# One-core hybrid decoder layer: the first two products of four pairs open the front, and attention's side work is dealt in steps of three matmuls

## Chip, cores and metric

The kernel runs on one core of a Trainium2 chip. The metric is device time in microseconds (us) of one execution; lower is better. PE is the matmul engine (TensorE), DVE is VectorE, ACT is ScalarE, POOL is GpSimd, SP is SyncE, which here only issues DMAs, in order.

## The reference, cut to what matters

A decoder layer on 1024 tokens of width 1024, all in float32. The change touches the first part alone, up to `y_fox` before its output projection:

```python
h = rmsnorm(x, norm_mix_g)
proj = h @ w_in                              # 1024 x 1024 by 1024 x 4104
u_pool, q, k, v, f_logit, g_logit = split(proj)   # 512 | 512 | 512 | 512 | 8 | 2048
y_pool = pool_mixer(u_pool, pool_w, pool_scale) @ w_pool_out
# pool_mixer: trailing means over 2, 4, 8, 16 tokens minus the token, in 4 groups
# of 128 channels, then a 128 x 128 map (pool_w) and a scale per channel
y_fox = forgetting_attention(q, k, v, f_logit + b_forget) @ w_fox_out
# 8 heads of 64; causal softmax of q k / 8 + c[t] - c[s], c = cumsum(log_sigmoid(f))
gates = sigmoid(g_logit + b_gate); g_pool, g_fox = gates[:, :1024], gates[:, 1024:]
x = x + (g_pool * y_pool + g_fox * y_fox) @ w_out
# then cross attention to 256 memory tokens, a SwiGLU FFN and a last rmsnorm
```

## The kernel before

**Precision.** Every float32 operand is split into a high part (ACT copies it to the reduced type that PE takes) and a low part (DVE subtracts the high part from the operand). A product of two operands is then three matmuls, `mm3` at L1857 to L1859: low by high, high by high, high by low. Such a group of three on 512 columns is called a step below.

**Front.** `x` is loaded in eight tiles of 128 tokens, normalised, and multiplied by `w_in` two column blocks of 128 at a time: 16 *pairs* (the columns of the gates, the pool mixer's input, v, q, k). One pair is a two-by-two block product (tokens in two halves, the 1024 inputs in two halves, two column blocks), done with seven products P1 to P7 instead of eight, by a Strassen-Winograd scheme. A product is four steps, 12 matmuls. Its token operands B11, B21, B22, T3, T1, T2, T4 are the same for all pairs; they are made once, in 28 *units* of four transposes each (`front_unit_of`), whose high and low halves ACT and DVE take from PSUM (`front_unit_hi`, `front_unit_lo`). Units 0 to 7 make B11 and B21, units 8 to 27 the others; `UNITS_AFTER` says behind which product each stands, `UNITS_FOR` which must be finished before a product. The differences behind T1, T2, T4 (`tok_f`) and T3 (in `x_t` itself) are GpSimd's, as are the four differences of weight blocks of each pair (`front_sum`, `s_sum`), which P7, P6, P3 and P5 use. P1, P2 and P4 use raw blocks of the weights (`raw_f` for even pairs, `w_raw` for odd).

`STAGE` is the order of the products on PE, and ACT and DVE walk it as well: behind product n they take PSUM to SBUF (ACT copies `p1_t`, `u2_t`, `u3_t`; DVE adds, in `front_evict`), split the units named for n, and split the weights of product n+4 (`LEAD1`; ring of six, `front_hi_of` and `front_lo_of`). Before the change the front opens with P1, P2 of pairs 0 and 1, then the rest of pair 0, then the rest of pair 1. Within pair 1, 32 matmuls of the forget logits are put in (`forget_products`, L1922). The chain to the logarithm of their sigmoid (`log_sigmoid`) is cut into pieces that DVE does behind products named in `LOG_AT`; one piece is a reciprocal of 8x1024 (L1357). Its running sum is stored as `negc_dram` and read back, broadcast over 128 partitions, one 512 KB DMA for each head (`negc`, L769, on GpSimd's queue). Four products of the last pair (P7, P4, P5, P3) are deferred into attention.

**Attention.** 32 units u (four head pairs by eight tiles of 128 queries). For unit u, PE computes the scores of both heads (L2045, L2046, causal mask added by L2048); DVE subtracts `negc` and finds the maximum in one custom instruction (L1523, "bias" below); ACT takes exp (L1043); DVE takes a reciprocal of the sum (L1534) and multiplies (L1536). Within the turn of unit u+1, PE transposes these probabilities in groups of four to eight tiles (`transposed`, L2012), ACT and DVE copy them to SBUF, and PE multiplies by v (L2065). Between these stands side work, `beside(u, part)`, in two parts a unit:

- units 0 to 3: one of the four deferred products each, two steps a part;
- units 4 to 11: one of eight steps of the pool map each (PSUM bank 7; ACT and DVE take it as `d_hi`, `d_lo`);
- units 12 to 27: one of 16 groups of the pool output projection each, two steps a part. All groups use bank 7; DVE multiplies a finished group by its gate (`pool_gated`, L1505, `za`), and the next group waits for that (`za_done`);
- units 28 to 31: none.

After attention come `fox_group`s (the output projection of attention), the rest of the mixer, cross attention and the FFN; the change leaves them alone, except for counts in semaphores and for when the second half of the gates (`gf`) is loaded.

## Time and profile before

| | |
|---|---|
| time, median of 3 runs | 1552.71 us (1552.63 to 1554.48) |
| the profiled execution's own time | 1553.15 us |
| its span | 1551.3 us |
| busy PE, DVE, ACT, POOL in the span | 1454.3, 1019.5, 618.6, 483.9 us |
| front, first product to the last one before attention | 20.7 to 368.7 us |
| attention's 32 units | 368.7 to 584.3 us |

The profile is of one execution; its time is 0.4 us above the median of the runs. Matmuls overlap in the pipeline of PE, so the spacing of their starts is what a stream of them costs. "PEclk" is the clock that was granted to PE, as a share of its full speed.

### The profile page before, as it was taken

The numbers are of one execution on the slowest core, as the hardware profiler recorded it, in microseconds if no ns is written. First come the engines' busy times: TensorE is split into PE (matmuls) and PEld (weight loads), VectorE is DVE, ScalarE is ACT, GpSimd is POOL, SyncE is SP. The second block draws the span as 40 slices with busy tenths as digits, with TensorE's granted clock in tenths as the row PEclk, the third lists the DMA queues.
The fourth block names the chain that finished last, engine by engine and source line by source line (L and its number), as shares of the span: only waits on it lengthen the run. The fifth ranks groups of instructions, "written<-read, shape, count | busy, mean of one in ns | idle before, by whom it ended". The sixth has DMA issues, their size and how long they took to land.

```text
span 1551.3 us, 19160 instructions
## 1 busy us (share of the span) xinstructions
PE 1454.3 (94%) x7132; PEld 1196.3 (77%) x7132; DVE 1019.5 (66%) x1422; ACT 618.6 (40%) x1146; POOL 483.9 (31%) x381
## 2 busy tenths in 40 slices
...
GB/s 177 48 69 103 82 111 106 69 99 95 126 82 123 76 143 28 217 41 82 95 55 27 109 53 76 109 111 108 94 119 115 102 102 127 317 262 95 107 97 129
DMA packets 100461, 166.22 MB, mean 107 GB/s; under 512 B 6921, under 2 KB 58633, under 8 KB 98961
## 3 DMA queue, kind: packets, MB, share of 16 engines
...
## 4 chain that ended last, share of the span: by engine, by line
PE 82%; DVE 7%; POOL 3%; issue 3%; ACT 2%; DMA 2%; SPq 0%; POOLq 0%; DVEq 0%; ACTq 0%
PE ps L1857 25%; PE ps L1858 24%; PE ps L1859 24%; PE ps L2065 2%; PE ps L2012 2%; DVE t_lo L1273 1%; PE ps L2045 1%; DVE s_lo L1273 1%; PE ps L2046 1%; DMA x_t<-in_x 1%; POOL w_lo L713 1%; POOL rstd L705 1%; PE ps L1922 0%; DMA negc<-negc_dram 0%; DVE f_d L1357 0%
## 5 line engine op out<-in xcount | busy, mean ns | idle before, releaser
L1857 PE MATMUL ps<-t_lo,s_hi 128*128 128x512 f32 x308 | 120.6, 392 | 4.0 <-DVE t_lo L1273 3.4
L1859 PE MATMUL ps<-t_hi,s_lo 128*128 128x512 f32 x308 | 119.9, 389 | 0.0
L1858 PE MATMUL ps<-t_hi,s_hi 128*128 128x512 f32 x308 | 119.9, 389 | 0.0
L1857 PE MATMUL ps<-h_lo_T,w_hi 128*128 128x512 f32 x256 | 102.9, 402 | 8.5 <-issue 6.5
L1858 PE MATMUL ps<-h_hi_T,w_hi 128*128 128x512 f32 x256 | 101.8, 398 | 0.0
L1859 PE MATMUL ps<-h_hi_T,w_lo 128*128 128x512 f32 x256 | 101.6, 397 | 0.0
L1204 ACT ACTIVATE s_hi<-w_raw 128x512 fp32r<-128x512 f32 x77 | 48.7, 632 | 129.6 <-PE ps L1859 110.6
L1273 DVE TENSOR_TENSOR s_lo<-w_raw,s_hi 128x512 fp32r<-128x512 f32 x77 | 65.4, 849 | 51.4 <-ACT s_hi L1204 51.4
L1220 ACT ACTIVATE p_sb<-ps 128x512 f32<-128x512 f32 x22 | 13.1, 598 | 185.9 <-PE ps L1859 185.9
L1857 PE MATMUL ps<-h_lo_B,w_hi 128*128 128x512 f32 x192 | 78.3, 408 | 5.5 <-DVE w_lo L1273 5.5
L1857 PE MATMUL ps<-hf_lo_T,w_hi 128*128 128x512 f32 x212 | 82.5, 389 | 0.0
L1858 PE MATMUL ps<-hf_hi_T,w_hi 128*128 128x512 f32 x212 | 82.5, 389 | 0.0
L1859 PE MATMUL ps<-hf_hi_T,w_lo 128*128 128x512 f32 x212 | 82.5, 389 | 0.0
L1858 PE MATMUL ps<-h_hi_B,w_hi 128*128 128x512 f32 x192 | 77.3, 403 | 0.0
L1859 PE MATMUL ps<-h_hi_B,w_lo 128*128 128x512 f32 x192 | 77.1, 401 | 0.0
L881 ACT ACTIVATE w_hi<-w_raw 128x1024 fp32r<-128x1024 f32 (+1 forms) x33 | 34.4, 1044 | 100.4 <-PE ps L1859 95.1
L1273 DVE TENSOR_TENSOR w_lo<-s_sum,w_hi 128x512 fp32r<-128x512 f32 x64 | 46.1, 723 | 40.4 <-ACT w_hi L914 39.9
L1857 PEld LDWEIGHTS ps<-t_lo,s_hi 128*128 128x128 f32 x308 | 57.8, 188 | 19.2 <-issue 7.5
L1273 DVE TENSOR_TENSOR t_lo<-wq_B,t_hi 128x512 fp32r<-128x512 f32 x77 | 72.4, 940 | 0.0
L1857 PE MATMUL ps<-hf_lo_B,w_hi 128*128 128x512 f32 x164 | 66.0, 403 | 5.6 <-DVE hf_lo_B L1273 5.6
L1259 DVE TENSOR_TENSOR w_lo<-w_raw,w_hi 128x1024 fp32r<-128x1024 f32 (+1 forms) x29 | 35.0, 1205 | 50.8 <-ACT w_hi L881 48.8
L1273 DVE TENSOR_TENSOR w_lo<-w_raw,w_hi 128x512 fp32r<-128x512 f32 x45 | 51.0, 1135 | 26.1 <-ACT w_hi L914 26.1
...
## 6 DMA issues: line engine op xcount, KB each, us to landing
...
```

The lines of the kernel that those rows point to most:

```text
L705: nc.gpsimd.tensor_tensor(rstd[:, n:n + 1], ms[:, n:n + 1], minus_half[:], ALU.pow).then_inc(rstd_ready, 1)
L713: nc.gpsimd.tensor_tensor(w_lo[n % SLOTS][:], w_raw[n % RAWS][:], w_hi[n % SLOTS][:].bitcast(FP32), ALU.subtract).then_inc(lo_ready, 1)
L881: nc.scalar.activation(w_hi[n % SLOTS][:, 0:w], w_raw[n % RAWS][:, 0:w], ACT.Copy).then_inc(hi_ready, 1)
L1204: nc.scalar.activation(s2_hi[n % SLOTS2][:], s_raw(n % SLOTS2), ACT.Copy).then_inc(s_split_hi, 1)
L1259: nc.vector.tensor_tensor(w_lo[n % SLOTS][:, 0:w], w_raw[n % RAWS][:, 0:w], w_hi[n % SLOTS][:, 0:w].bitcast(FP32), ALU.subtract).then_inc( ...
L1273: nc.vector.tensor_tensor(out, a, hi.bitcast(FP32), ALU.subtract).then_inc(done, 1)
L1857: nc.tensor.matmul(dst, w_h, x_l, start=start, stop=False, skip_group_check=onto)
L1858: nc.tensor.matmul(dst, w_h, x_h, start=False, stop=False, skip_group_check=onto)
L1859: return nc.tensor.matmul(dst, w_l, x_h, start=False, stop=stop, skip_group_check=onto)
L2012: last = nc.tensor.transpose(ps[:, 4 + g % 2, tile_of(j - j0)], prob[v % 2][:, a, tile_of(j)], ident[:])
L2045: nc.tensor.matmul(dst, q1a[:, tile_of(i)], k1a[:, keys], start=True, stop=False)
L2065: last = nc.tensor.matmul(ps[a * DH:(a + 1) * DH, 6, 0:P], v_sb[:, j, hc:hc + DH], prob_t[:, a, tile_of(j)], start=j == 0, stop=j == v % T)
```

## The change

**Order of the front.** P1 and P2 of pairs 0 to 3 come first (eight products, `EARLY` = 4), then the rest of pairs 0 and 1 mixed, then the rest of pairs 2 and 3. The token units move with `UNITS_AFTER`. To make this possible the first column block of pairs 0 and 1 is loaded first, the first blocks of pairs 2 and 3 are loaded into tiles of their own (`e_raw`), the second blocks follow, and the first results of four pairs have a place of their own (`c_first`). PSUM banks are dealt anew (`front_bank`). GpSimd's differences of weights come later in its order, and the four differences behind T3 go to DVE (`token_less`). `SPLITS_IN` says behind which product which weights are split; from product 14 on it is n+4 as before.

**Forget chain.** It begins behind the third product of pair 2 instead of the first, and its reciprocal is cut into four of 8x256.

**Attention.** `values(u-2)` replaces the value product one unit late. The side work is a list of 88 steps (16 of the deferred products, 8 of the pool map, 64 of the output groups), and part p of unit u does the steps from `FILL[2u+p]` on: one a part in units 0 to 11, then 2, 1, 2, 1, 2 in turn up to unit 31. The pool map's steps use banks 3, 7 and 1 in turn. DVE gates an output group in the part that `GATED_IN` names. Two of the first three `negc` broadcasts no longer wait for the last split of the front.

```diff
-STAGE = ([(0, P1), (0, P2), (1, P1), (1, P2)] + [(0, q) for q in (P3, P5, P6, P7, P4)]
-         + [(1, q) for q in (P3, P6, P5, P7, P4)]
-         + [(g, q) for g in range(2, LAST_PAIR) for q in STEADY] + [(LAST_PAIR, q) for q in (P1, P2, P6)])
+EARLY = 4
+STAGE = ([(g, q) for g in range(EARLY) for q in (P1, P2)]
+         + [(0, P3), (0, P5), (0, P6), (0, P7), (1, P3), (1, P5), (0, P4), (1, P6), (1, P7), (1, P4)]
+         + [(g, q) for g in (2, 3) for q in (P3, P5, P6, P7, P4)]
+         + [(g, q) for g in range(EARLY, LAST_PAIR) for q in STEADY] + [(LAST_PAIR, q) for q in (P1, P2, P6)])
 DEFER = (P7, P4, P5, P3)
...
-UNITS_AFTER = {0: (8, 9), 1: (10, 11), 2: (12, 13), 3: (14, 15), 4: (16, 17), 5: (18, 19), 6: (20, 21, 22, 23), 7: (24, 25, 26, 27)}
-UNITS_FOR = {P1: 8, P2: 8, P3: 13, P5: 16, P6: 20, P7: 24, P4: 28}
-SPLIT_AT = {2: 0, 6: 1, 9: 2, 13: 3, 17: 4, 21: 5, 25: 6, 29: 7}
+UNITS_AFTER = {2: (8, 9), 3: (10, 11), 4: (12, 13), 5: (14, 15), 7: (16, 17), 8: (18, 19), 9: (20, 21, 22, 23),
+               12: (24, 25), 13: (26, 27)}
+UNITS_FOR = {(0, P1): 7, (0, P2): 8, (0, P3): 12, (0, P5): 16, (0, P6): 20, (0, P7): 24, (0, P4): 28}
+SPLITS_IN = {0: (3,), 2: (4, 5), 3: (6,), 4: (7,), 5: (8,), 6: (9,), 7: (10, 11), 9: (12,), 10: (13, 14), 11: (15,), 12: (16,), 13: (17,)}
+SPLIT_AT = {5: 0, 9: 1, 11: 2, 13: 3, 18: 4, 23: 5, 28: 6, 32: 7}
+FILL = [0]
+for part in range(8 * T):
+    FILL.append(FILL[-1] + (1 if part < 24 else (2, 1, 2, 1, 2)[(part - 24) % 5]))
+GATED_IN = {part: v for part in range(24, 8 * T) for v in range(16) if FILL[part] <= 24 + 4 * v + 3 < FILL[part + 1]}
+MIX_BANK = (3, 7, 1)
+
+
+def summed_at(g, q):
+
+    return {P2: ("C11",), P6 if g < EARLY else P5: ("U4", "C12"), P7: ("C22",), P4: ("C21",)}.get(q, ())
+
+
+def splits_in(n):
+
+    return SPLITS_IN.get(n, (n + LEAD1,) if 14 <= n < N_FRONT - LEAD1 else ())
 
 
...
+    if g < EARLY:
+        return {P2: 4 + g % 2, P3: 4 + 2 * (g % 2), P5: 5 + 2 * (g % 2), P4: 4 + 2 * (g % 2)}.get(q, g)
...
-            load_front(0)
+            for g in range(2):
+                load_first(g, 0)
             for t in range(4, T):
                 sp.dma_start(x_t[t][:], x2[tile_of(t), :]).then_inc(x_loaded[t], 16)
-            load_front(1)
+            for g in range(2):
+                load_early(g + 2)
+            for g in range(2):
+                load_first(g, 1)
             sp.wait_ge(ss_ready, T)
...
-                front_sum(0, t - 4)
                 rstd_of(t)
             for t in range(4):
                 pool.wait_ge(xn_ready, 4 + t + 1)
                 nc.gpsimd.tensor_tensor(tok_f[:, t, :], x_t[4 + t][:, 0:HALF], x_t[t][:, 0:HALF], ALU.subtract).then_inc(t_sum, 1)
             nc.gpsimd.memset(f_w[:, :, HEADS:F_ROWS].bitcast(FP32), 0.0).then_inc(consts_set, 1)
+            for i in range(4):
+                front_sum(0, i)
             for t in range(4):
                 pool.wait_ge(unit_done, 12 + t + 1)
                 nc.gpsimd.tensor_tensor(tok_f[:, t, :], x_t[4 + t][:, HALF:], tok_f[:, t, :], ALU.subtract).then_inc(t_sum, 1)
-            for t in range(4):
-                nc.gpsimd.tensor_tensor(x_t[4 + t][:, 0:HALF], x_t[4 + t][:, HALF:], x_t[4 + t][:, 0:HALF], ALU.subtract).then_inc(t_sum, 1)
+            for i in range(4):
+                front_sum(1, i)
             for t in range(4):
                 pool.wait_ge(unit_done, 16 + t + 1)
                 nc.gpsimd.tensor_tensor(tok_f[:, t, :], tok_f[:, t, :], x_t[t][:, HALF:], ALU.subtract).then_inc(t_sum, 1)
-            for g in range(1, NF):
+            for g in range(2, NF):
...
-            pool.wait_ge(op_lo, N_FRONT)
+            pool.wait_ge(op_lo, NTH1[LAST_PAIR - 1, P4] + 1)
             for h in range(HEADS):
+                if h == 2:
+                    pool.wait_ge(op_lo, N_FRONT)
...
+                if 2 <= part < 6:
+                    quarter = slice((part - 2) * 2 * P, (part - 1) * 2 * P)
+                    fstep(nc.vector.reciprocal(f_d[:, quarter], f_b[:, quarter]))
...
+            def token_less(t):
+
+                dve.wait_ge(t_sum, t + 1)
+                nc.vector.tensor_tensor(x_t[4 + t][:, 0:HALF], x_t[4 + t][:, HALF:], x_t[4 + t][:, 0:HALF],
+                                        ALU.subtract).then_inc(t3_ready, 1)
...
+            def fill(f):
+
+                if f < 16:
+                    d, k = divmod(f, 4)
+                    if k == 0:
+                        pe.wait_ge(op_lo, N_STAGE + d + 1)
+                        if d:
+                            pe.wait_ge(def_ev, d)
+                    front_product(N_STAGE + d, 7, k, k + 1)
+                elif f < 24:
+                    m = f - 16
+                    g, h = divmod(m, 2)
+                    pe.wait_ge(lo_ready, C_PW + 1)
+                    pe.wait_ge(d_lo_ready, g + 1)
+                    if m < 3:
+                        pe.wait_ge(def_ev, 4)
+                    else:
+                        pe.wait_ge(mix_lo, m - 2)
+                    last = mm3(ps[:, MIX_BANK[m % 3], :], w_hi[C_PW % SLOTS][:, tile_of(g)], w_lo[C_PW % SLOTS][:, tile_of(g)],
+                               d_hi[:, g, half_of(h)], d_lo[:, g, half_of(h)], True, True)
+                    last.then_inc(mix_done if m < 7 else w_used, 1)
+                else:
+                    v, k = divmod(f - 24, 4)
                     c, h = divmod(v, 2)
                     n = C_PO + c // 2
+                    if k == 0:
                         pe.wait_ge(lo_ready, n + 1)
                         if v == 0:
                             pe.wait_ge(mix_lo, 2 * NG)
                         else:
                             pe.wait_ge(za_done, v)
+                    w = slice(2 * P * k + (c % 2) * P, 2 * P * k + (c % 2 + 1) * P)
+                    last = mm3(ps[:, 7, :], w_hi[n % SLOTS][:, w], w_lo[n % SLOTS][:, w],
+                               d_hi[:, k, half_of(h)], d_lo[:, k, half_of(h)], k == 0, k == 3)
+                    if k == 3:
                         last.then_inc(po_done if v % 4 < 3 else w_used, 1)
+
+            def beside(u, part):
+                for f in range(FILL[2 * u + part], FILL[2 * u + part + 1]):
+                    fill(f)
+
+            def values(v):
+
+                pe.wait_ge(pt_act, 2 * v + 2)
+                if v >= 4:
+                    pe.wait_ge(pt_dve, groups_before(v + 1) - 2 * (v + 1))
+                if v:
+                    pe.wait_ge(pv_copied, v)
+                for j in range(v % T + 1):
+                    for a in range(2):
+                        hc = (2 * (v // T) + a) * DH
+                        last = nc.tensor.matmul(ps[a * DH:(a + 1) * DH, 6, 0:P], v_sb[:, j, hc:hc + DH],
+                                                prob_t[:, a, tile_of(j)], start=j == 0, stop=j == v % T)
+                last.then_inc(pv_done, 1)
...
-                    beside(0, 1)
                 v = u - 1
                 groups = list(enumerate(groups_of(v % T))) if u else []
                 if u and i == 0:
-
+                    values(u - 2)
                     pe.wait_ge(prob_ready, 2 * u)
                     transposed(v, groups[:2])
                 if u < PAIRS * T:
                     pe.wait_ge(qk_lo, 8 * p + 8)
                     if p == 1:
                         pe.wait_ge(q2_zeroed, 4)
+                    if u == 12:
+                        pe.wait_ge(mix_lo, 2 * NG)
                     for a in range(2):
                         if u:
                             pe.wait_ge(sc_biased, 2 * (u - 1) + a + 1)
@@ -2048,23 +2179,16 @@
                                 last = nc.tensor.matmul(dst[:, (n - 1) * P:], ident_r[:], mask_r[:], start=False, stop=True)
                         last.then_inc(sc_done, 1)
                 if i:
+                    if u >= 2:
+                        values(u - 2)
                     pe.wait_ge(prob_ready, 2 * u)
                     transposed(v, groups[:2])
-                if u:
+                if u and u < PAIRS * T:
                     beside(u, 0)
-                    transposed(v, groups[2:])
+                transposed(v, groups[2:])
+                if u < PAIRS * T:
                     beside(u, 1)
-                    pe.wait_ge(pt_act, 2 * u)
-                    if v >= 4:
-                        pe.wait_ge(pt_dve, groups_before(u) - 2 * u)
-                    if v:
-                        pe.wait_ge(pv_copied, v)
-                    for j in range(v % T + 1):
-                        for a in range(2):
-                            hc = (2 * (v // T) + a) * DH
-                            last = nc.tensor.matmul(ps[a * DH:(a + 1) * DH, 6, 0:P], v_sb[:, j, hc:hc + DH],
-                                                    prob_t[:, a, tile_of(j)], start=j == 0, stop=j == v % T)
-                    last.then_inc(pv_done, 1)
+            values(PAIRS * T - 1)
```

Two places where the order of instructions shows what moves; each row is one kind of instruction of an engine in program order, with its line, its output and inputs and their shape (L1273 of before is L1345 of after: a low part).

DVE before, rows 9 to 20 of its program, in the opening: `w_lo<-raw_f` and `w_lo<-w_raw` are low parts of raw weights, `w_lo<-s_sum` of differences of weights, `h_lo` of token units, L1269 the norm, L1314 an eviction.

```order
L1273 TENSOR_TENSOR w_lo<-raw_f,w_hi 128x512
L1273 TENSOR_TENSOR h_lo_B<-ps,h_hi_B 128x4x128 x2
L1269 SCALAR_TENSOR_TENSOR x_t<-x_t,rstd,gain 128x1024 x2
L1273 TENSOR_TENSOR w_lo<-w_raw,w_hi 128x512
L1314 TENSOR_TENSOR c_st<-ps,p_t 128x512
L1273 TENSOR_TENSOR h_lo_B<-ps,h_hi_B 128x4x128 x2
L1273 TENSOR_TENSOR w_lo<-w_raw,w_hi 128x512
L1273 TENSOR_TENSOR w_lo<-s_sum,w_hi 128x512 x2
L1273 TENSOR_TENSOR h_lo_T<-ps,h_hi_T 128x4x128 x2
L1273 TENSOR_TENSOR w_lo<-s_sum,w_hi 128x512
L1314 TENSOR_TENSOR c_st<-ps,p_t 128x512
L1273 TENSOR_TENSOR h_lo_T<-ps,h_hi_T 128x4x128 x2
```

DVE in the changed kernel, rows 21 to 32, from the last raw weights of the early pairs on: L1504 is a difference behind T3, `f_raw` are the forget weights.

```order
L1345 TENSOR_TENSOR w_lo<-e_raw,w_hi 128x512
L1388 TENSOR_TENSOR c_first<-ps,p_t 128x512
L1345 TENSOR_TENSOR h_lo_T<-ps,h_hi_T 128x4x128 x2
L1504 TENSOR_TENSOR x_t<-x_t 128x512 x2
L1345 TENSOR_TENSOR w_lo<-s_sum,w_hi 128x512
L1504 TENSOR_TENSOR x_t<-x_t 128x512 x2
L1345 TENSOR_TENSOR w_lo<-s_sum,w_hi 128x512
L1388 TENSOR_TENSOR c_first<-ps,p_t 128x512
L1345 TENSOR_TENSOR h_lo_T<-ps,h_hi_T 128x4x128 x2
L1345 TENSOR_TENSOR w_lo<-s_sum,w_hi 128x512 x2
L1345 TENSOR_TENSOR h_lo_T<-ps,h_hi_T 128x4x128 x2
L1541 TENSOR_TENSOR f_raw<-f_raw 128x32
```

The four differences of `x_t` now stand among DVE's low parts, where before there were none.

PE before, unit 20 of attention, from the mask behind its second head's scores to the first scores of unit 21; in brackets the semaphores that a row waits for.

```order
L2048 MATMUL ps<-mask_r,ident_r 128x128
L2012 MATMUL ps<-ident,prob 128x128 [waits prob_ready]
L2012 MATMUL ps<-ident,prob 128x128 x7
L1857 MATMUL ps<-d_lo,w_hi 128x512 [waits za_done,lo_ready]
L1858 MATMUL ps<-d_hi,w_hi 128x512
L1859 MATMUL ps<-d_hi,w_lo 128x512
...
L2065 MATMUL ps<-prob_t,v_sb 64x128 [waits pv_copied,pt_dve,pt_act]
L2065 MATMUL ps<-prob_t,v_sb 64x128 x7
L2045 MATMUL ps<-k_00,q_00 128x512 [waits sc_biased,qk_lo]
```

PE in the changed kernel, unit 20 (L2133 are value products, L2142 transposes, L1944 to L1946 a step, L2176 scores).

```order
L2179 MATMUL ps<-mask_r,ident_r 128x128
L2133 MATMUL ps<-prob_t,v_sb 64x128 [waits pv_copied,pt_dve,pt_act]
L2133 MATMUL ps<-prob_t,v_sb 64x128 x5
L2142 MATMUL ps<-ident,prob 128x128 [waits prob_ready]
L2142 MATMUL ps<-ident,prob 128x128 x7
L1944 MATMUL ps<-d_lo,w_hi 128x512
...
L1944 MATMUL ps<-d_lo,w_hi 128x512 [waits za_done,lo_ready]
L1945 MATMUL ps<-d_hi,w_hi 128x512
L1946 MATMUL ps<-d_hi,w_lo 128x512
L2176 MATMUL ps<-k_00,q_00 128x512 [waits sc_biased,qk_lo]
```

The value product moved ahead of the transposes and belongs to the unit before; of the three steps of unit 20 the last one now begins a new output group, and the wait for `za_done` stands ahead of it, with the next unit's scores behind it.

## Rows read from the trace of the kernel before

**Rows 1.** The page's first part: busy us, share of the span, instructions.

```profile
PE 1454.3 (94%) x7132; PEld 1196.3 (77%) x7132; DVE 1019.5 (66%) x1422; ACT 618.6 (40%) x1146; POOL 483.9 (31%) x381
```

**Rows 2.** Table of stretches: from:to, length; busy PE, PEld, DVE, ACT, POOL; PEclk, DMA share, GB/s.

```profile
20.70:98.08 77.38, 61.78 (x256) 46.51 (x257) 42.99 (x50) 30.11 (x55) 43.24 (x36) 0.83 0.31 64
...
140.00:368.70 228.70, 228.37 (x1024) 189.00 (x1022) 137.59 (x181) 87.12 (x155) 72.28 (x49) 1.00 0.44 94
368.70:396.78 28.08, 21.61 (x110) 16.60 (x109) 11.85 (x39) 11.43 (x31) 1.68 (x3) 0.88 0.51 178
396.78:433.27 36.49, 26.03 (x194) 22.07 (x193) 32.14 (x57) 26.65 (x50) 1.07 (x2) 0.86 0.37 115
433.27:447.57 14.30, 13.09 (x116) 10.35 (x114) 11.05 (x35) 10.21 (x30) 0.00 (x0) 1.00 0.18 58
447.57:584.29 136.72, 125.79 (x974) 103.41 (x972) 101.94 (x229) 79.92 (x178) 1.62 (x3) 1.00 0.29 101
```

**Rows 3.** Timeline, opening: start, length, what, xcount [idle before <- its releaser].

```profile
20.70 0.79 PE L1857 MATMUL ps<-h_lo_B,w_hi 128*128 128x512 f32 x1 [2.22 <-DVE w_lo L1273]
...
40.41 1.03 PE L1900 MATMUL ps<-ident,tok_f 128*128 128x128 f32 x8
...
42.21 1.28 ACT L936 ACT_TABLE_LOAD   x1
...
56.29 0.47 PE L1857 MATMUL ps<-h_lo_T,w_hi 128*128 128x512 f32 x1 [3.55 <-issue]
...
70.34 0.63 PE L1858 MATMUL ps<-h_hi_T,w_hi 128*128 128x512 f32 x1
...
70.77 0.63 PE L1859 MATMUL ps<-h_hi_T,w_lo 128*128 128x512 f32 x1
...
80.69 0.39 PE L1858 MATMUL ps<-h_hi_T,w_hi 128*128 128x512 f32 x1
...
80.92 0.39 PE L1859 MATMUL ps<-h_hi_T,w_lo 128*128 128x512 f32 x1
```

**Rows 4.** One tile, `raw_f`, to 40 us: duration min/median/max in ns, first and last start.

```profile
L914 ACT ACTIVATE w_hi<-raw_f x2: 613/618/622, 19.0 to 22.1; 128x512 fp32r<-128x512 f32 x2
L1273 DVE TENSOR_TENSOR w_lo<-raw_f,w_hi x2: 679/682/685, 20.0 to 27.1; 128x512 fp32r<-128x512 f32 x2
```

**Rows 5.** One tile, `w_raw`, to 40 us: its loads.

```profile
L529 SPq DMA_DIRECT2D w_raw<-in_w_in x2: 747/1690/2632, 9.4 to 10.2; - x2
...
DMA to landing us min/median/max: 15.7/16.0/16.3
```

**Rows 6.** Groups by line: DVE from 28, GpSimd from 10 to 82 us.

```profile
L1273 DVE TENSOR_TENSOR w_lo<-raw_f,w_hi 128x512 fp32r<-128x512 f32 x1 | 1.5, 1505 | 0.2 <-ACT w_hi L914 0.2
...
L751 POOL TENSOR_TENSOR tok_f<-x_t,tok_f 128x512 f32<-128x512 f32 x4 | 5.5, 1406 | 4.2 <-PE ps L1900 4.2
```

**Rows 7.** Timeline at the forget chain's reciprocal.

```profile
120.86 6.54 DVE L1357 RECIPROCAL f_d<-f_b 8x1024 f32<-8x1024 f32 x1
...
128.18 0.50 PE L1857 MATMUL ps<-h_lo_B,w_hi 128*128 128x512 f32 x1 [2.71 <-DVE w_lo L1273]
```

**Rows 8.** Timeline at the head of attention.

```profile
370.47 0.50 PE L1857 MATMUL ps<-h_lo_T,w_hi 128*128 128x512 f32 x1 [1.60 <-ACT mask_r L1010]
...
371.31 1.68 POOL L769 DMA_DIRECT2D negc<-negc_dram  x3 [17.13 <-DVE w_lo L1273]
...
378.13 0.29 DVE L1523 CUSTOM_DVE_ANT_0 prob<-ps,negc 128x128 f32<-128x128 f32 x1 [7.38 <-DMA negc<-negc_dram]
```

**Rows 9.** Groups by line: DVE, 396.78 to 433.27 us.

```profile
L1548 DVE SCALAR_TENSOR_TENSOR d_lo<-ps,ps_scale,d_hi 128x512 fp32r<-128x512 f32 x4 | 3.0, 742 | 0.0
```

**Rows 10.** Timeline, unit 20 of attention.

```profile
504.62 0.16 DVE L1534 RECIPROCAL prob_inv<-prob_sum 128x1 f32<-128x1 f32 x1 [1.55 <-ACT prob L1043]
...
504.80 0.40 PE L1859 MATMUL ps<-d_hi,w_lo 128*128 128x512 f32 x1
...
506.09 0.68 DVE L1505 TENSOR_TENSOR za<-ps,g_st 128x512 f32<-128x512 f32 x1
```

More of the change, by code:

```diff
@@ L142, in front_counts @@
             copied[what, g] = nc_
-        for what in {P2: ("C11",), P5: ("U4", "C12"), P7: ("C22",), P4: ("C21",)}.get(q, ()):
+        for what in summed_at(g, q):
             ns_ += 1
@@ L243, in build @@
         c_st = place("c_st", 152, [P, 4, HALF])
+        e_raw = [[place(f"e_raw{i}{half}", 16 + 4 * i + 2 * half, [P, 4, P]) for half in range(2)] for i in range(2)]
+        c_first = place("c_first", 24, [P, EARLY, HALF])
+        u2_last = place("u2_last", 182, [P, HALF])
         p1_t, u2_t, u3_t = (place(f"{name}_t", kb, [P, HALF]) for name, kb in (("p1", 176), ("u2", 178), ("u3", 180)))
@@ L255, in build @@
         d_lo = place("d_lo", 16, [P, NG, S], F32R)
+        qk_first = place("qk_first", 148, [P, 2, HALF])
         qk_st = place("qk_st", 32, [P, 2, HALF])
@@ L262, in build @@
         k1 = [[place(f"k1_{i}{a}", (80, 100)[i] + 4 * a, [P, S], F32R) for a in range(2)] for i in range(2)]
-        negc = [place(f"negc{i}", 108 + 4 * i, [P, S]) for i in range(3)]
+        negc = [place(f"negc{i}", kb, [P, S]) for i, kb in enumerate((112, 116, 108))]
         prob = [place(f"prob{i}", 120 + 8 * i, [P, 2, S]) for i in range(2)]
@@ L556, in _ @@
                 sp.dma_start(f_raw[:, 0:KD, :], cols(w_in, COL_F, HEADS)).then_inc(f_w_in, 16)
-            store_c(0, "C11")
-            store_c(1, "C11")
-            for g in range(2):
+            for g in range(EARLY):
+                store_c(g, "C11")
+            load_front(2)
+            store_c(0, "C12")
+            store_c(0, "C22")
+            load_front(3)
+            store_c(0, "C21")
+            for what in ("C12", "C22", "C21"):
+                store_c(1, what)
+            for g in (2, 3):
                 load_front(g + 2)
@@ L562, in _ @@
                     store_c(g, what)
-            for g in range(2, LAST_PAIR):
+            for g in range(EARLY, LAST_PAIR):
                 store_c(g, "C11")
@@ L621, in _ @@
                     load_raw(SPLIT_AT[u] + 2)
-            for n in range(SPLIT_AT[29] + 3, C_FF):
+            for n in range(SPLIT_AT[PAIRS * T] + 3, C_FF):
                 load_raw(n)
@@ L722, in front_sum @@
                     for half in range(2):
-                        pool.wait_ge(pair_in[g % 2][half], 16 * (g // 2 + 1))
+                        pool.wait_ge(pair_in[g % 2][half], 16 * (g // 2 + 2))
                     if g:
```

342 lines of the change are left out of this document (187 added, 155 removed).

## Prediction

> **What bounds the kernel now.** I read the page first: the matmul engine (PE) is busy 94% of the span [rows 1], so only its idle or slow time can be won. The table by stage says where that lies [rows 2]. From 140 to 368.7 us PE is busy 228.4 of 228.7 us: nothing to win there. The opening (20.7 to 98.1) has 15.6 us without PE, at a mean granted clock of 0.83. Attention (368.7 to 584.3) has 6.5, 10.5, 1.2 and 10.9 us idle in its four stretches, 29 us in all, and a clock of 0.88 and 0.86 in the first two. From 396.8 to 433.3 VectorE (DVE) is busy 32.1 of 36.5 us: there DVE, not PE, is the limit.
>
> The timeline gives the unit prices [rows 3]. Matmuls of 512 columns start 0.23 us apart at the full 2.4 GHz (80.69, 80.92) and 0.43 us apart at the half clock of 1.2 GHz (70.34, 70.77), so a front product of 12 costs 2.72 or 5.1 us. Eight transposes (two token units) take 1.03 us. The half clock stands where PE had idled: at the first product, and after waits such as the 3.55 us before 56.29.
>
> **The opening.** Before, by 98.1 us PE has done 12 products, the 20 remaining token units and the 32 forget matmuls. In the new order the first matmul behind the forget matmuls has 16 products behind it, so the two points differ by four products, 4 x 2.72 = 10.9 us. The new point's floor: start at 20.7 as now, since the same chain of x, norm, transposes and split leads to it; 16 x 2.72 = 43.5; units 20 x 0.52 = 10.4; forget 32 x 0.23 = 7.4; and some 3.3 us because the first 7 us run at the half clock: 85.3 us. To this come the waits that I find by walking the order:
> - Third pair's first product. After product 2 ACT has six passes over 128x512 (a copy, two unit halves, the sigmoid, two splits; some 0.6 each [rows 4]) and a table load of 1.28 [rows 3], about 5; then DVE cuts a low part (0.68, or 1.5 when GpSimd runs [rows 4, 6]): 5.6 to 6.4 us. PE has two units, a product and two units for it, 4.8. Wait 0.8 to 1.6.
> - Between 50 and 66 us DVE is the late one: it has four differences taken over from GpSimd, three low parts of T operands at a time, the units' low parts and the forget weights. With 0.68 a piece PE waits 1.4 us there, with 1.5 it waits 5.6.
> - (0,P7) now follows (0,P6) at once and waits for ACT's copy of the bank, a pass and its signals: 0.7. The last T4 units need both halves before (0,P4), an ACT and a DVE pass: 1.4.
>
> So 4 to 9 us of waits: the point falls at 89.3 to 94.5 us. GpSimd works almost without a pause from 31 to 70 us in the new order, so I go near the upper end, 93: gain 98.1 + 10.9 - 93 = **16** (14.5 to 20).
>
> The loads moved on the sync queue are covered. Pair 1's half tiles used to be issued at 9.4 to 10.2 us and landed 16 us later [rows 5]; pair 2's take their place in the queue and are first split near 36 us. The second halves of pairs 0 and 1 come behind them and are first read by GpSimd near 38 us. That is some 10 us of slack; if it were gone, the opening would lose about what it gains.
>
> A row speaks against the change: a low part cut from SBUF took 0.68 us with GpSimd quiet [rows 4] and 1.5 us beside one of its 1.4 us differences [rows 6]. I count 17 such operations of DVE in the stretch; with GpSimd at work four fifths of the time that is 17 x 0.65 = 11 us more on DVE, of which PE feels the 4 to 5 between the two cases above. The Trainium skill (SBUF — State Buffer, Who interferes with whom) says that DVE's second port pair is shared with GpSimd and is an exclusive lock. By that rule each meeting costs the whole GpSimd operation; the row agrees in kind, with 0.8 us of 1.4. That is the second rival.
>
> **Pairs 2 and 3.** P6 and P7 stand side by side twice more, where P5 stood between: 2 x 0.7 = **+1.4**.
>
> **The forget chain.** Now one reciprocal of 6.54 us holds DVE, and PE waits 2.7 us for a low part behind it [rows 7]; then some 8 matmuls run 0.2 us slower each, 1.6. Cut in four it is 1.6 us at a time, and the splits run four products (10.9 us) ahead: hidden. **-4.3** (0 to -4.5).
>
> **Head of attention.** DVE is held until the broadcast of negc lands: its issue waits for the last split of the front, 371.3, and DVE starts its first bias at 378.1 [rows 8], with PE's next scores behind that. The new kernel issues two of the broadcasts after pair 14's last split, some 15 us earlier (seven splits, most of them a product apart); so the landing is hidden. The 1.6 us that PE waits for the identity's copy stays [rows 8]. Up to 396.8 PE does 21.6 us of work in 28.1 [rows 2], of which 16 side steps of three matmuls (16 x 0.68 = 10.9), with about 2 us lost at the half clock; in the new order it does 8 of them (5.4) there: 21.6 - 10.9 - 2 + 5.4 + 1.6 = 15.7 if the units' chains hide. **-12.5** (-9 to -14). Half of the deferred work is only moved into units 4 to 7, which have PE time to spare.
>
> **Units 4 to 7.** DVE is the limit. It loses four low parts of the pool mix, 4 x 0.74 [rows 9], and gains two sums of the last pair, 0.7 each like other passes of that size [rows 4]. 32.1 - 3.0 + 1.4 = 30.5, and the 4 us of gaps stay: 34.5. **-2** (0 to -5). The values' lag gives little here, for PE is not the late one.
>
> **Units 8 to 11.** Two mixes a unit instead of one: four more low parts on DVE (3.0) in a stretch where DVE already has 11.1 of 14.3 us; and the scores of unit 12 now wait for the last mix, because a mix bank is one of theirs: about 1.5. **+4** (+2 to +6).
>
> **Units 12 to 31.** The same 64 side steps as before in the same stretch, only spread to its end: PE's 125.8 us of work stay. The 10.9 us of idle time should go (most of it is in the last four units, which had no side work). But in the new order eight output groups end inside one piece and the next group begins there, in the same bank 7: PE must wait for DVE to gate it. Four of these are in a unit's first piece, right behind DVE's bias: a pass and its signal, 0.9 each. Four are in the second piece (units 15, 20, 25, 30), where DVE gates only after the unit's probabilities. Unit 20 shows what that is: PE would be there at 504.8, and DVE's gating ran from 506.09 for 0.68 [rows 10], 2.1 to 2.2 us. Behind that wait stand the next unit's scores, and DVE's next bias behind them. Sum 3.6 + 8.4 = 12, and 2 at the tail: 139.8 against 136.7. **+3** (-6 to +6).
>
> The gate loads are now issued after the last side step instead of three units earlier; the first is needed only behind the first output group. I cost it at nothing; at most 3.
>
> **Sum.** -16 + 1.4 - 4.3 - 12.5 - 2 + 4 + 3 = -26.4, against the profiled execution's 1553.15: 1526.8. The median of the runs is 0.4 below that execution, so the forecast is **1526.5**.
>
> **Rivals.**
> - Attention gives more. The waits of the late value products for ACT's copies end, and the crossings fall on waits that were there anyway. Then units 12 to 31 give -6 and units 8 to 11 only +1: 12 us better, 1514. For it: the value products' waits have no other cause; against: the crossings are plain in the order.
> - The opening is paced by DVE and GpSimd. If each of the 17 operations waits for a whole GpSimd operation (1.4), DVE is 24 us longer instead of 11, PE's waits grow by about 10 and with them come spells of the half clock: the opening gives 1 to 5 instead of 16, 1537 to 1541. The skill's rule named above points this way.
> - Slower than before. Bank 7 is the one bank for all output groups. If each crossing waits for DVE's whole turn of a unit (101.9 / 20 = 5.1 busy [rows 2], and 1.5 in which DVE waits for exp [rows 10]), it is 8 x 6.6 = 53 instead of 12: +41, 1567. It decides from a mean wait of 4.8 us ((26.4 + 12) / 8). Against: DVE's bias and exp are under way when PE arrives.
> - The opening does nothing, since the tiles of pairs 2 and 3 land late: 1542. Against: the 10 us of slack.
>
> **Numbers.** My forecast (1517 to 1537) 0.48; more from attention 0.2; the paced opening 0.18; no gain in the opening 0.04; slower 0.06; gains eaten on both sides until nothing is left 0.04. The range must leave out no more than 0.2: 1511 to 1543. About 0.2% (3 us) is what a measurement can tell from no change: faster 0.90, same 0.04, slower 0.06.
>
> **What would show it.** In the changed profile: the matmul behind the forget matmuls near 93 us, with no wait over 4 us after 21; no 2.7 us wait near 125; the first bias of attention right behind its scores; units 4 to 7 still 33 to 36 us with DVE busy nearly throughout; unit 12's scores waiting for DVE; PE waits inside units 15, 20, 25, 30 for the gating. The prediction is wrong if the opening's point is beyond 100, or if attention takes more than 215 us or less than 190 from the front's last product.

## The result, and the profile after

The changed kernel takes 1540.78 us (median of 4 runs, 1539.89 to 1541.75), against 1552.67 for the kernel before: a ratio of 0.9923, 95% interval 0.9906 to 0.9941. It is faster by 12 us where 26 were forecast; the time itself lies inside the range that the prediction gave. The profiled execution's span is 1538.5 us, against 1551.3.

The first part of the page of the changed kernel:

```profile
PE 1447.2 (94%) x7132; PEld 1192.7 (78%) x7132; DVE 1026.3 (67%) x1430; ACT 618.2 (40%) x1146; POOL 479.5 (31%) x377
```

PE's matmuls are the same 7132 as in [rows 1]; they were busy 7 us less, and the mean granted clock of the execution is 0.984 against 0.975. Where the 12.8 us of the span came from is in the table of stretches of the changed kernel (columns as in [rows 2]): opening to the first matmul behind the forget matmuls, rest of the front, units 0 to 3, 4 to 7 and 8 to 11, units 12 to 31 in two halves (418.86 to 461.82 and 461.82 to 573.97), and everything behind attention. The last row is units 12 to 31 as a whole.

```profile
20.82:88.49 67.67, 63.67 (x304) 49.01 (x305) 48.61 (x60) 34.56 (x61) 39.04 (x33) 0.97 0.50 90
88.49:347.13 258.64, 254.96 (x1137) 210.14 (x1135) 169.76 (x209) 104.03 (x178) 79.86 (x55) 1.00 0.43 97
347.13:360.72 13.59, 11.88 (x73) 9.74 (x73) 7.67 (x30) 9.01 (x28) 0.53 (x1) 1.00 0.46 136
360.72:396.55 35.83, 27.64 (x218) 22.45 (x216) 32.09 (x60) 26.38 (x51) 1.06 (x2) 0.95 0.44 143
396.55:418.86 22.31, 17.81 (x113) 14.98 (x113) 16.85 (x44) 14.07 (x35) 0.00 (x0) 0.81 0.29 90
418.86:461.82 42.96, 36.03 (x231) 29.80 (x232) 25.41 (x50) 21.51 (x43) 1.05 (x2) 0.82 0.23 80
461.82:573.97 112.15, 97.94 (x757) 80.16 (x755) 74.09 (x174) 57.89 (x133) 0.53 (x1) 1.00 0.21 69
573.97:1538.50 964.53, 929.76 (x4278) 770.28 (x4276) 640.79 (x788) 339.14 (x600) 349.97 (x262) 0.99 0.34 114
...
418.86:573.97 155.11, 133.97 (x985) 109.96 (x985) 99.50 (x224) 79.40 (x175) 1.58 (x3) 0.95 0.22 72
```

Against [rows 2], term by term:

| stretch | forecast | measured | from |
|---|---|---|---|
| opening | -16 | -20.5 | 98.08 + 10.9 - 88.49 |
| rest of the front | -2.9 | -1.1 | 368.70 - 98.08 - 10.9 = 259.7, now 258.64 |
| units 0 to 3 | -12.5 | -14.5 | 28.08, now 13.59 |
| units 4 to 7 | -2 | -0.7 | 36.49, now 35.83 |
| units 8 to 11 | +4 | +8.0 | 14.30, now 22.31 |
| units 12 to 31 | +3 | +18.4 | 136.72, now 155.11 |
| behind attention | 0 | -2.5 | 1551.3 - 584.29 = 967.0, now 964.53 |

So the front and the head of attention gave 36 us, 5 more than forecast, and the rest of attention took 26 of them back, where 5 had been forecast (units 4 to 31). Most of the 2.5 us behind attention is not the change's: the versions below run the same work there in 965.4 to 967.1 us, the kernel before in 967.0.

### The profile page after: what moved, and what is told of

Same layout as the page of the kernel before. It is cut to its first block, busy times and chain, and to the rows that moved or that the text cites. A ratio compares the mean times of both kernels' runs of the same rounds, so it can differ in the third digit from the quotient of the medians.

```text
span 1538.5 us, 19182 instructions
## 1 busy us (share of the span) xinstructions
PE 1447.2 (94%) x7132; PEld 1192.7 (78%) x7132; DVE 1026.3 (67%) x1430; ACT 618.2 (40%) x1146; POOL 479.5 (31%) x377
## 4 chain that ended last, share of the span: by engine, by line
PE 81%; DVE 9%; ACT 4%; issue 2%; POOL 2%; DMA 1%; POOLq 0%; SPq 0%; DVEq 0%; ACTq 0%
PE ps L1944 25%; PE ps L1946 25%; PE ps L1945 25%; PE ps L2133 2%; DVE t_lo L1345 1%; PE ps L2142 1%; DVE s_lo L1345 1%; DVE prob L1606 1%; PE ps L2176 1%; PE ps L2177 1%; ACT prob L1112 1%; POOL w_lo L773 1%; DMA x_t<-in_x 1%; DVE prob L1621 1%; PE ps L1991 0%
## 5 line engine op out<-in xcount | busy, mean ns | idle before, releaser
L1944 PE MATMUL ps<-t_lo,s_hi 128*128 128x512 f32 x308 | 120.6, 392 | 4.0 <-DVE t_lo L1345 3.5
L1946 PE MATMUL ps<-t_hi,s_lo 128*128 128x512 f32 x308 | 119.9, 389 | 0.0
L1944 PE MATMUL ps<-h_lo_T,w_hi 128*128 128x512 f32 x256 | 101.5, 396 | 7.7 <-ACT u_t L1035 3.6
L1946 PE MATMUL ps<-h_hi_T,w_lo 128*128 128x512 f32 x256 | 100.0, 391 | 0.0
L1345 DVE TENSOR_TENSOR s_lo<-w_raw,s_hi 128x512 fp32r<-128x512 f32 x77 | 65.7, 853 | 51.3 <-ACT s_hi L1276 51.3
L1944 PE MATMUL ps<-hf_lo_T,w_hi 128*128 128x512 f32 x212 | 82.5, 389 | 0.0
L1946 PE MATMUL ps<-hf_hi_T,w_lo 128*128 128x512 f32 x212 | 82.5, 389 | 0.0
L1944 PE MATMUL ps<-h_lo_B,w_hi 128*128 128x512 f32 x192 | 76.4, 398 | 3.1 <-DVE h_lo_B L1345 2.6
L1946 PE MATMUL ps<-h_hi_B,w_lo 128*128 128x512 f32 x192 | 75.5, 393 | 0.0
L1944 PEld LDWEIGHTS ps<-t_lo,s_hi 128*128 128x128 f32 x308 | 57.8, 188 | 19.1 <-issue 7.5
L1345 DVE TENSOR_TENSOR t_lo<-wq_B,t_hi 128x512 fp32r<-128x512 f32 x77 | 72.4, 940 | 0.0
L1944 PE MATMUL ps<-hf_lo_B,w_hi 128*128 128x512 f32 x164 | 65.8, 401 | 5.6 <-DVE hf_lo_B L1345 5.6
L1946 PEld LDWEIGHTS ps<-t_hi,s_lo 128*128 128x128 f32 x308 | 57.8, 188 | 12.2
L1945 PEld LDWEIGHTS ps<-t_hi,s_hi 128*128 128x128 f32 x308 | 57.8, 188 | 11.8
```

The source lines that it names most:

```text
L1345: nc.vector.tensor_tensor(out, a, hi.bitcast(FP32), ALU.subtract).then_inc(done, 1)
L1944: nc.tensor.matmul(dst, w_h, x_l, start=start, stop=False, skip_group_check=onto)
L1945: nc.tensor.matmul(dst, w_h, x_h, start=False, stop=False, skip_group_check=onto)
L1946: return nc.tensor.matmul(dst, w_l, x_h, start=False, stop=stop, skip_group_check=onto)
```

## Where units 8 to 31 lose it

A *piece* here is one part of a unit's side work. A *crossing* is a piece in which one output group ends and the next begins in the same bank 7, so that PE must wait inside the piece until DVE has gated the first.

Groups by line, PE, units 12 to 31 of the changed kernel (busy us, mean ns; idle before, what ended most of it): the value products, and the first matmul of a side step. The last row is the value products of the kernel before.

```profile
L2133 PE MATMUL ps<-prob_t,v_sb 128*64 128x128 f32 x420 | 29.7, 290 | 1.2 <-issue 1.2
L1944 PE MATMUL ps<-d_lo,w_hi 128*128 128x512 f32 x64 | 29.0, 452 | 19.3 <-DVE za L1588 19.3
...
L2065 PE MATMUL ps<-prob_t,v_sb 128*64 128x128 f32 x410 | 27.2, 277 | 7.9 <-issue 7.1 <-ACT prob_t L1036 0.7
```

PE waits 19.3 us for DVE to gate output groups. The timeline has nine such waits over half a microsecond: four in the first piece of units 13, 18, 23 and 28 (4.04, 0.88, 2.73, 1.42 us), four in the second piece of units 15, 20, 25 and 30 (2.67, 2.43, 1.28, 2.48), and 0.88 in unit 19, where a group ends in the first piece and the next begins in the second. The second-piece waits are what the prediction worked out from unit 20 of before (8.9 us, forecast 8.4). The first-piece ones were put at 0.9 each and are 9.1 together. The value products wait 1.2 us instead of 7.9. Rows of unit 12's first scores and of units 15, 20 and 23:

```profile
418.86 0.76 PE L2176 MATMUL ps<-k,q 128*128 128x512 f32 x1 [4.50 <-DVE d_lo L1635]
456.81 0.47 PE L1944 MATMUL ps<-d_lo,w_hi 128*128 128x512 f32 x1 [2.67 <-DVE za L1588]
489.29 0.47 PE L1944 MATMUL ps<-d_lo,w_hi 128*128 128x512 f32 x1 [2.43 <-DVE za L1588]
510.62 0.47 PE L1944 MATMUL ps<-d_lo,w_hi 128*128 128x512 f32 x1 [2.73 <-DVE za L1588]
```

The timeline of unit 13 of the changed kernel shows why the first piece waits (each row: start, length, what; DVE's rows, then PE's):

```profile
429.70 1.41 DVE L1491 SCALAR_TENSOR_TENSOR q<-qk_st,q 64x512 fp32r<-64x512 f32 x2 [1.86 <-ACT q L993]
431.13 1.23 DVE L1331 TENSOR_TENSOR w_lo<-w_raw,w_hi 128x1024 fp32r<-128x1024 f32 x1
432.27 0.95 DVE L1606 CUSTOM_DVE_ANT_0 prob<-ps,negc 128x768 f32<-128x768 f32 x1
...
434.03 0.69 DVE L1588 TENSOR_TENSOR za<-ps,g_st 128x512 f32<-128x512 f32 x1
...
430.42 0.40 PE L1946 MATMUL ps<-d_hi,w_lo 128*128 128x512 f32 x1
434.86 0.77 PE L1944 MATMUL ps<-d_lo,w_hi 128*128 128x512 f32 x1 [4.04 <-DVE za L1588]
435.43 0.63 PE L1945 MATMUL ps<-d_hi,w_hi 128*128 128x512 f32 x1
```

PE is done with the group at 430.8. DVE is then still on the low parts of the next head pair's q (for which it had waited for ACT) and on a split of a weight chunk; only then come two biases and the gating. Behind the wait PE's matmuls take 0.63 us, the half clock. PE is busy 134.0 us in units 12 to 31 for the work that took 125.8 (plus one value product, 0.5); the 7.7 us between are the half clock. It stands in three spells: behind the wait of unit 12's scores (4.50 us), behind unit 13's gating (4.04) and behind unit 15's (2.67). Windows of 4 us from these spells:

```profile
420.00:424.00 4.00, 4.00 (x24) 3.36 (x23) 1.67 (x4) 0.28 (x1) 0.00 (x0) 0.52 0.00 0
436.00:440.00 4.00, 4.00 (x14) 3.31 (x13) 2.56 (x7) 1.78 (x3) 0.00 (x0) 0.50 0.00 0
456.00:460.00 4.00, 3.19 (x27) 2.81 (x29) 2.04 (x4) 0.25 (x1) 0.00 (x0) 0.75 0.37 134
```

The first spell is not the gating's. The old deal (below) has it too, without any wait for the gating, and PE is busy 128.7 us there: 2.4 of the 7.7 us. That leaves 5.3 for the crossings.

## The experiments

Behind each time stands its ratio to the kernel before, with its interval; the changed kernel's is 0.9923. Differences between versions are differences of these ratios, 0.001 being 1.55 us. An interval is 0.0013 to 0.0018 either way, so a difference of two versions is uncertain by some 0.002, or 3 us.

**The deal without crossings.**

```diff
-    FILL.append(FILL[-1] + (1 if part < 24 else (2, 1, 2, 1, 2)[(part - 24) % 5]))
+    FILL.append(FILL[-1] + (1 if part < 24 else (2, 2, 1, 1, 2)[(part - 24) % 5]))
```

> Only the deal of units 12 to 31 changes, from 2, 1, 2, 1, 2 to 2, 2, 1, 1, 2 steps a piece: the same 64 steps, but no output group begins in the piece in which the one before ends. Theory A (the crossings in bank 7, with DVE's gating between): the waits for za, 18.8 us in nine places in the changed kernel, fall to under 5, the half clock behind the two largest goes too (some 5 us): 1522 to 1527 us. Theory B (DVE is late by itself, since the weights' splits stand ahead of its bias in units 13, 18, 23 and 28): the waits only move to the scores, 1536 to 1541. Theory C (the value products two units late keep PE waiting): no change, 1539 to 1542.

Measured: 1527.78 us, 0.9837 (0.9823 to 0.9850), 13 us less. Units 12 to 31 fall from 155.1 to 141.5:

```profile
418.43:559.94 141.51, 131.48 (x985) 108.60 (x985) 99.02 (x224) 79.65 (x175) 1.58 (x3) 0.96 0.25 79
```

and one larger wait for the gating is left, with three of 0.88:

```profile
442.40 0.77 PE L1944 MATMUL ps<-d_lo,w_hi 128*128 128x512 f32 x1 [2.60 <-DVE za L1588]
```

That is unit 14, where a group ends in the first piece and the next begins in the second. Theory A holds, with a time just above its range; what is left is the same wait with a little more room.

**The weight splits one unit later.**

```diff
-SPLIT_AT = {5: 0, 9: 1, 11: 2, 13: 3, 18: 4, 23: 5, 28: 6, 32: 7}
+SPLIT_AT = {5: 0, 9: 1, 11: 2, 14: 3, 19: 4, 24: 5, 29: 6, 32: 7}
```

> Deal as in the changed kernel; the splits of four weight chunks move from units 13, 18, 23, 28 (which all have a crossing in their first piece) to 14, 19, 24, 29 (which have none). Theory B: the waits of those four crossings (4.04, 0.88, 2.73 and 1.42 us) fall to 0.9 each, and the half clock behind the first goes: 1532 to 1535. Theory A with DVE on time anyway: within 2 us of the changed kernel. Theory C: no change.

Measured: 1536.87 us, 0.9897 (0.9883 to 0.9910), 4 us less. In unit 13 the bias now starts behind the q parts at once, and the wait is 2.79 instead of 4.04:

```profile
431.89 0.96 DVE L1606 CUSTOM_DVE_ANT_0 prob<-ps,negc 128x768 f32<-128x768 f32 x1
...
434.48 0.47 PE L1944 MATMUL ps<-d_lo,w_hi 128*128 128x512 f32 x1 [2.79 <-DVE za L1588]
```

Units 23 and 28 go from 2.73 and 1.42 to 1.58 and 0.88; the second-piece waits stay. So theory B is a part of it, though the time is above its range: of the 9.1 us in first pieces the splits were 2.9. Some 0.9 in each is the gating itself, and the rest is in units 13 and 23, where the low parts of q (13) and k (23) stand ahead of the bias too.

**Value products one unit late again.** The call of `values(u - 2)` becomes `values(u - 1)` behind `beside(u, 1)`.

> The value product goes back to the end of the unit behind (one late, behind the second piece); all else as in the changed kernel. Theory C: the loss of attention goes with it, 1525 to 1532. Theories A and B: the crossings stay, and the value products wait for the copies of the last transposes as before: 1541 to 1548.

Measured: 1541.83 us, 0.9927 (0.9913 to 0.9940): no difference from the changed kernel. The nine waits for the gating are all there (3.11 us in unit 13 to 0.88). Theory C falls.

**The old deal.**

```diff
-    FILL.append(FILL[-1] + (1 if part < 24 else (2, 1, 2, 1, 2)[(part - 24) % 5]))
+    FILL.append(FILL[-1] + (1 if part < 24 else 2 if part < 56 else 0))
```

> Two steps a piece in units 12 to 27 and none in 28 to 31, as before the change; all else as in the changed kernel, the late value products too. Theory A: no crossings, so units 12 to 31 fall from 155.1 to the 136.7 of before and some 5 us of half clock from the wait at unit 12: 1523 to 1530, and 4 to 9 us more than the deal without crossings that fills the last four units. Theories B and C: 1535 or more.

Measured: 1521.41 us, 0.9791 (0.9778 to 0.9804), 20 us less than the changed kernel and 7 less than the deal without crossings, where 4 to 9 more had been expected. Units 0 to 3, 4 to 7, 8 to 11 and 12 to 31, and two groups of PE in the last:

```profile
347.50:361.00 13.50, 11.79 (x74) 9.81 (x74) 7.66 (x30) 9.07 (x28) 0.53 (x1) 1.00 0.47 137
360.94:397.81 36.87, 29.00 (x217) 23.83 (x215) 32.09 (x60) 26.31 (x51) 1.05 (x2) 0.91 0.44 140
397.81:417.55 19.74, 14.90 (x112) 12.06 (x113) 16.65 (x44) 13.92 (x36) 0.00 (x0) 1.00 0.31 101
417.55:552.72 135.17, 128.70 (x985) 108.14 (x985) 99.34 (x224) 79.65 (x175) 1.59 (x3) 0.98 0.31 102
```

```profile
L2133 PE MATMUL ps<-prob_t,v_sb 128*64 128x128 f32 x420 | 28.5, 282 | 2.3 <-issue 2.2
L1944 PE MATMUL ps<-d_lo,w_hi 128*128 128x512 f32 x64 | 27.3, 426 | 0.0
```

No wait for the gating is left, for every group ends with its unit. And the value products idle only 2.3 us although the last four units have no side work, so the spread steps had little to fill there.

**Whole groups spread to the end** (with the two edits on unit 12 below): four units with a group each, one without, four times.

```diff
-    FILL.append(FILL[-1] + (1 if part < 24 else 2 if part < 56 else 0))
+    FILL.append(FILL[-1] + (1 if part < 24 else 2 if (part - 24) % 10 < 8 else 0))
```

> As the kernel with the split in unit 12 (0.976), but the 16 output groups are spread to the end as whole units: four units with one group each (two steps a piece), one unit without, four times. Every group ends with its unit, none crosses, and the last four units have three groups. If the room between a group's end and the next one's start is all that matters: 0.974 to 0.977. If spreading the steps to the last units costs by itself (the deal without crossings was 6 us above the old deal): 0.979 to 0.981. If filling the last four units pays the 10 us that stood idle there before the change: 0.970.

Measured: 1516.82 us, 0.9758 (0.9741 to 0.9774), the same as its base. Units 12 to 31:

```profile
414.03:548.39 134.36, 125.44 (x985) 105.37 (x985) 103.23 (x233) 82.54 (x182) 1.58 (x3) 1.00 0.31 106
```

Spreading by itself costs nothing and gives nothing measurable; that leaves the room between a group's end and the next start as what the deals differ in.

**Old deal, value products one late** (the edit of the third experiment on the old deal).

> The old deal with the value product one unit late as before. If two units late is what fills the gaps of the last four units, which have no side work: 5 to 9 us more, 0.982 to 0.985. If the lag is worth nothing (as it was with the crossings, where going back cost 1 us): 0.979 to 0.980.

Measured: 1524.72 us, 0.9812 (0.9798 to 0.9826), 3 us more, at the edge of the error. The value products idle 5.3 us instead of 2.3, which agrees: the lag is worth 3 us once the crossings are gone, under the 5 to 9 expected.

**Unit 12 by bank.**

```diff
-                    if u == 12:
-                        pe.wait_ge(mix_lo, 2 * NG)
                     for a in range(2):
+                        if u == 12:
+                            pe.wait_ge(mix_lo, 6 + a)
```

> On the kernel with the old deal (two steps a piece in units 12 to 27; 0.979 of the time before). Each head's scores of unit 12 wait only for the pool map's step that used a bank of that head, not for all eight. If the wait of 4.8 us there costs time by itself: 2 to 4 us less, 0.9765 to 0.978. If DVE's queue (a weight split and two low parts ahead of the next bias) sets the pace whatever PE does: the same, 0.979.

Measured: 1519.30 us, 0.9777 (0.9764 to 0.9790), 2 us less, within the error of no difference by itself. **Then the weight split of unit 11 moved to unit 12** (`11: 2` becomes `12: 2` in `SPLIT_AT`, and the later ones as in the second experiment).

> As the kernel with the old deal whose unit 12 waits by bank (0.978), and the split of a weight chunk moves from the head of unit 11 to the head of unit 12, so that DVE and ACT come to the last two low parts of the pool map 1.2 us earlier. If DVE's queue in unit 11 is what unit 12 waits for: 1 to 3 us less, 0.976 to 0.977. If the chunk only delays unit 12's bias instead: the same, 0.978.

Measured: 1516.11 us, 0.9759 (0.9744 to 0.9774). The two edits together give 5 us, clear of the error; the share of each is not. Units 8 to 11 and 12 to 31, and the wait of unit 12's scores, 4.84 us in the old deal, which now falls behind the first head's scores and so into the second stretch:

```profile
396.30:412.49 16.19, 16.19 (x112) 13.49 (x113) 12.46 (x36) 10.57 (x29) 0.00 (x0) 0.89 0.28 92
412.49:547.26 134.77, 125.60 (x986) 105.48 (x985) 103.45 (x233) 82.61 (x182) 1.58 (x3) 1.00 0.32 106
```

```profile
415.31 0.50 PE L2176 MATMUL ps<-k,q 128*128 128x512 f32 x1 [1.85 <-DVE d_lo L1635]
```

The clock is 1.00 from unit 12 on. With the kernel of whole groups this is the fastest version: 25 us under the changed kernel, 38 under the kernel before. Units 8 to 31 take 151.0 us, as long as before the change (14.30 + 136.72), with four pool map steps more in them; the old deal took 154.9 (19.74 + 135.17). So nearly all of the 38 us come from the front and the head of attention.

**Deferred products in units 0 to 3** (old deal; two steps a piece there, none in 4 to 7, and `last_pair(u)` in each).

> Old deal, and the four deferred products as before, two steps a piece in units 0 to 3 with their sums on DVE there, none in 4 to 7. By the prediction (half of them only moved into units with PE time to spare): 5.4 us more up to unit 4 and 1 to 2 less in units 4 to 7, 0.981 to 0.983. If units 4 to 7 pay for them in full: 0.979.

Measured: 1523.85 us, 0.9807 (0.9794 to 0.9820), 2.5 us more, at the edge of the error. Units 0 to 3 and 4 to 7:

```profile
349.18:368.00 18.82, 17.22 (x97) 14.22 (x97) 10.34 (x36) 9.77 (x29) 0.53 (x1) 1.00 0.71 224
368.00:402.98 34.98, 24.91 (x194) 20.53 (x192) 29.83 (x55) 25.20 (x47) 1.05 (x2) 0.85 0.29 98
```

The head is 5.3 us longer (13.5 in the old deal), units 4 to 7 1.9 us shorter (36.87): both as the prediction had it.

**Late broadcasts** (old deal; `if h == 2` becomes `if h == 0`, so that all wait for the front's last split).

> The old deal, with all negc broadcasts again behind the last split of the front. By the prediction: DVE's first bias waits some 6 us for the landing, PE has only small work left and loses 4 to 8 us with the half clock behind it, 0.982 to 0.984. If units 4 to 7, where DVE is the limit, give it back: under 2 us, 0.979 to 0.980.

Measured: 1531.48 us, 0.9853 (0.9837 to 0.9870), 9.6 us more, beyond the 4 to 8 expected. Units 0 to 3, and PE's wait behind DVE's first bias:

```profile
348.55:373.78 25.23, 15.20 (x73) 12.18 (x73) 7.95 (x30) 9.16 (x28) 1.66 (x3) 0.73 0.35 115
```

```profile
359.83 0.55 PE L2176 MATMUL ps<-k,q 128*128 128x256 f32 x1 [7.35 <-DVE neg_max L1606]
```

**One reciprocal** (old deal; the four quarters in one instruction again).

> The old deal, and the forget chain's reciprocal in one piece of 6.5 us again. By the prediction's term: 3 to 5 us more, 0.981 to 0.982. If splits run far enough ahead in the new order to cover it: 0.979.

Measured: 1520.41 us, 0.9789 (0.9776 to 0.9803): no difference.

```profile
109.83 6.54 DVE L1432 RECIPROCAL f_d<-f_b 8x1024 f32<-8x1024 f32 x1
...
117.15 0.50 PE L1942 MATMUL ps<-h_lo_T,w_hi 128*128 128x512 f32 x1 [1.14 <-DVE w_lo L1345]
```

**T3's differences back on GpSimd** (old deal; ahead of pair 1's differences).

> Old deal, and the four differences behind T3 back on GpSimd, in front of pair 1's differences. If GpSimd's own queue is the tight one in the opening: its work for pair 1 and for T4 comes 5.6 us later and PE waits 2 to 5 us more there, 0.980 to 0.982. If DVE is the tight one (four operations less on it, 4.4 us): the first matmul behind the forget matmuls comes up to 2 us earlier, 0.978.

Measured: 1521.90 us, 0.9795 (0.9782 to 0.9809): no difference. The forget matmuls start at 80.80 us, against 81.08 in the changed kernel. Neither queue was tight enough for that to matter.

## Why the prediction was wrong

**The opening: right in kind, too small.** Its point was put at 93, with 85.3 as the floor; it is at 88.49. All four waits that the prediction listed are there, 0.47, 1.07, 0.78 and 1.62 us, but they sum to 3.9, the lower end of the 4 to 9. The half clock ended some 4 us after the first product began, not 7.

```profile
35.82 0.50 PE L1944 MATMUL ps<-h_lo_B,w_hi 128*128 128x512 f32 x1 [0.47 <-DVE w_lo L1345]
...
58.93 1.22 PE L1991 MATMUL ps<-ident,x_t 128*128 128x128 f32 x8 [1.07 <-DVE h_lo_T L1345]
...
63.70 0.47 PE L1944 MATMUL ps<-h_lo_T,w_hi 128*128 128x512 f32 x1 [0.78 <-ACT u_t L1035]
...
75.53 0.47 PE L1944 MATMUL ps<-h_lo_T,w_hi 128*128 128x512 f32 x1 [1.62 <-issue]
...
104.88 0.47 PE L1944 MATMUL ps<-h_lo_T,w_hi 128*128 128x512 f32 x1 [2.01 <-ACT u_t L1035]
...
119.54 0.47 PE L1944 MATMUL ps<-h_lo_T,w_hi 128*128 128x512 f32 x1 [0.78 <-ACT u_t L1035]
```

DVE did pay beside GpSimd. Groups by line, DVE, the opening of the changed kernel:

```profile
L1345 DVE TENSOR_TENSOR w_lo<-s_sum,w_hi 128x512 fp32r<-128x512 f32 x10 | 9.4, 947 | 0.8 <-ACT w_hi L983 0.8
...
L1345 DVE TENSOR_TENSOR w_lo<-e_raw,w_hi 128x512 fp32r<-128x512 f32 x4 | 5.4, 1369 | 1.2 <-ACT w_hi L983 1.0
L1504 DVE TENSOR_TENSOR x_t<-x_t 128x512 f32<-128x512 f32 x4 | 4.2, 1094 | 0.0
...
L1345 DVE TENSOR_TENSOR w_lo<-w_raw,w_hi 128x512 fp32r<-128x512 f32 x3 | 3.1, 1024 | 0.3 <-ACT w_hi L983 0.3
```

Against 0.68 apiece these 21 operations cost some 8 us extra (22.1 - 21 x 0.68 = 7.8); 11 had been put on it, for 17 operations. PE felt little: of the waits above, 0.47 and 1.07 us are for DVE. So the second rival fell. The Trainium skill's rule (SBUF — State Buffer, Who interferes with whom: a lock on the shared port pair) agrees in kind with the stretched operations, the longest of which took 1.77 us, but where it hit, PE mostly had other work.

**The rest of the front.** P7 behind P6 costs 2.0 and 0.8 us in pairs 2 and 3, where 0.7 each had been put (the last two of the timeline rows above). The 2.7 us wait of [rows 7] is gone, but not because the reciprocal is cut: in one piece, at its new place in the order, it makes PE wait 1.14 us and the kernel no slower. So the prediction credited the cut with what the new order does without it. No run has the cut at the old place.

**Head and units 4 to 7: right.** The late broadcasts show what the early issue is worth, 10 us, and the deferred products in units 0 to 3 what their spreading is worth, some 2.5.

**Units 8 to 11: mis-sized.** +8 instead of +4. The wait of unit 12's scores was put at 1.5 us and is 4.50. The prediction had seen that these scores wait for the last pool map step, but not that DVE and ACT have a weight split to do in unit 11 ahead of it. Nor did it have a half clock there: the granted clock is 0.58 from 400 to 404 us, behind waits around the end of unit 7 (2.73 us before value products, 2.06 for a low part of k). Two edits there take units 8 to 31 of the old deal from 154.9 to 151.0.

**Units 12 to 31: here the prediction failed,** at three steps; +3 was forecast, and +18.4 came. First, "four of these are in a unit's first piece, right behind DVE's bias: a pass and its signal, 0.9 each". That takes DVE to have reached the bias; it had not, for a weight split in all four of these units, and low parts of q, k or attention's output in units 13, 23 and 28, stand ahead of it in DVE's order. The table of splits is in the diff and was not laid against the table of crossings. Measured: 9.1 us for 3.6 (only unit 18 kept to its 0.9), and 18.8 for all nine where 12 was put.

Second, no half clock was put behind these waits, though [rows 3] show it after a wait of 3.55 us: 7.7 us of PE time (134.0 - 125.8 - 0.5), of which 5.3 are the crossings' and 2.4 follow the wait of unit 12's scores.

Third, spreading the steps was to remove the 10.9 us of idle time. It does not. Taking units 8 to 31 together, PE idled 12.1 us before, 25.6 in the changed kernel, 11.3 in the old deal, 9.2 in the fastest version and 8.9 with whole groups spread: the 3 us that went are about what the value products' lag saves.

The third rival named the mechanism, a crossing that waits for DVE's whole turn; at 2.2 us on average over the eight crossings it came nowhere near the 4.8 that it needed to make the kernel slower. The prediction's own sign of being wrong, attention of over 215 us, came: 226.8 us (347.13 to 573.97).

**Behind attention** nothing was forecast, and the 2.5 us are in the main a spread between executions: 2.2 of them are PE's busy time for the same 4278 matmuls (931.9 and 929.8 us), and seven versions with the same code there take 965.4 to 967.1 us.
